# Value stage of a two-layer hybrid decoder step: prompt heads first, nine cache quads between them, the other seven behind with the first output steps

## What was changed

TensorE's order in the stage, ScalarE's and VectorE's to match, and the places in the transfer queue where output weights stand. Value quad 0 still comes ahead of the heads. Quads 1 to 8 stand in them by the table V_AT, which gives for each head the quads ahead of its transposes and those behind; heads 3 and 7 have none. Behind the heads come quads 9 to 12, output step 0, quad 13, output step 1, quads 14 and 15, the last sums of the samples, and output steps 2 and 3. The recurrence of the second half of the features goes behind the softmax of head 0 and the exponentials of the second half of the samples. The first two output weights are issued behind cache quads 28 and 29 (value quads 12 and 13), the other six behind the last one. No operation is added or left out.

```diff
+V_AT = [((1, 2), (3,)), ((4,), ()), ((), (5,)), ((), ()), ((6,), ()), ((7,), ()), ((8,), ()), ((), ())]
...
@@ sync: transfers
             for n in range(20, QUADS):
                 cache_quad(n)
-                if n >= QUADS - 3:
-                    weights_over(n - QUADS + 3)
-            for slot in range(3, W_SLOTS):
+                if n in (28, 29):
+                    weights_over(n - 28)
+            for slot in range(2, W_SLOTS):
                 weights_over(slot)
...
@@ scalar
-            input_roots(1)
...
                     sample_exp(1)
+                    input_roots(1)
...
-                if h == 4:
-                    sample_sums(0)
-                if h == 5:
-                    sample_out(0)
-                if h >= H - 2:
-                    act_hi(h - H + 2, 0, STEP0[OUT_AB])
-                if h == H - 1:
-                    sample_sums(1)
...
-                if h == H - 1:
-                    act_hi(2, 0, STEP0[OUT_AB])
...
+            sample_sums(0)
+            sample_out(0)
+            for l in range(UM - 1):
+                act_hi(l, 0, STEP0[OUT_AB])
+            sample_sums(1)
+            act_hi(UM - 1, 0, STEP0[OUT_AB])
             sample_out(1)
-            act_hi(3, 0, STEP0[OUT_AB])
...
@@ vector
             prompt_softmax(0)
-            recurrence(1)
             prompt_scale(0)
             prompt_softmax(1)
+            sample_scale(1)
+            recurrence(1)
             gated(1)
-            sample_scale(1)
...
-                if h == H - 2:
-                    sample_low(0)
-                if h >= H - 2:
-                    dve_lo(h - H + 2, 0, STEP0[OUT_AB])
-            dve_lo(2, 0, STEP0[OUT_AB])
             prompt_low(H - 1)
+            sample_low(0)
+            for l in range(UM):
+                dve_lo(l, 0, STEP0[OUT_AB])
             sample_low(1)
-            dve_lo(3, 0, STEP0[OUT_AB])
...
@@ tensor
             for h in range(H):
                 f = h % 2
+                first, then = V_AT[h]
                 if h + 1 < H:
                     prompt_scores(h + 1)
                 if h == 2:
                     probabilities(1)
-                if h == 5:
-                    sample_out(0)
-                if h == H - 1:
-                    pe.wait_ge(ybs_ready, 1)
-                    out_step(1)
-                sample_values(2 * h + 1)
-                if h == H - 2:
-                    pe.wait_ge(ya_ready, 1)
-                    out_step(0)
-                if h % 4 == 3:
-                    own_values(h // 4)
+                for n in first:
+                    sample_values(n)
+                if H - 1 in first:
+                    own_values(0)
                 pe.wait_ge(p_ready, h + 1)
...
-                if h + 1 < H:
-                    sample_values(2 * h + 2)
-                else:
-                    sample_out(1)
+                for n in then:
+                    sample_values(n)
                 pe.wait_ge(pt_taken, h + 1)
...
+            sample_out(0)
+            for n in range(9, 13):
+                sample_values(n)
+            pe.wait_ge(ya_ready, 1)
+            out_step(0)
+            sample_values(13)
+            pe.wait_ge(ybs_ready, 1)
+            out_step(1)
+            sample_values(14)
+            sample_values(15)
+            own_values(1)
+            sample_out(1)
             out_step(2)
             out_step(3)
             pe.wait_ge(yb_ready, H)
```

## The program it belongs to

```python
def hybrid_ab_mixer(xn, pos, conv_buf, h0, k_buf, v_buf, w_in, ..., w_out):
    xa, ga, q, k, v = jnp.split(xn @ w_in, [...], axis=-1)
    xc, new_conv = causal_dwconv(xa, conv_buf, conv_w, conv_b)
    h, h_last = rglru(xc, h0, wa, ba, wx, bx, lam)          # linear recurrence
    ya = h * jax.nn.gelu(ga.astype(F32))
    ...
    if k_buf is None:                                       # prompt: 8 heads of 128
        parts = [dilated_group_prompt(q, k, v, w, d) for (w, d) in DILATIONS]
    else:                                                   # samples: the cache and the new rows
        parts = [dilated_group_sample(q, k_all, v_all, w, d, wb) for (w, d) in DILATIONS]
    yb = merge_dilation_groups(parts).reshape(B, L, D_B)
    y = jnp.concatenate([ya, yb], axis=-1).astype(xn.dtype) @ w_out
```

## Where the time went without the edit

| | |
|---|---|
| time, median of 3 runs | 1199.1 us |
| profiled execution, its own time | 1193.88 us |
| its span | 1191.9 us |
| TensorE matmuls (PE) busy | 1096.5 us, 92% |
| VectorE (DVE) busy | 668.2 us, 56% |
| ScalarE (ACT) busy | 534.3 us, 45% |
| GpSimd (POOL) busy | 149.9 us, 13% |
| memory read, written | 218.10 MB, 41.73 MB, 218 GB/s over the span |

### Profiler output for the unedited kernel

One profiled execution on the slowest core, in us unless ns is written; L12 is line 12 of the kernel. 1 busy time (PEld: TensorE's weight loads), 2 busy tenths in 40 slices (PEclk: granted clock), 3 DMA queues, 4 the chain that ended last, 5 costly groups with the idle time before them and its releaser, 6 DMA issues.

```text
span 1191.9 us, 21680 instructions
## 1 busy us (share of the span) xinstructions
PE 1096.5 (92%) x8493; PEld 959.0 (80%) x8493; DVE 668.2 (56%) x953; ACT 534.3 (45%) x874; POOL 149.9 (13%) x204
## 2 busy tenths in 40 slices
PE   4998998767999999999899999999986999999996
PEld 4986877557999999999899865554635999999995
DVE  4568675422456544345996557685766366444333
ACT  5322635223455554334565344453523366553431
POOL 5133000000002220001300411000000003220000
PEclk9998999888999999999999999998996999999998
DMA  9697897798525555553643139899996534554541
GB/s 336 221 336 256 312 346 283 280 351 332 160 91 176 162 169 162 161 171 126 248 160 125 53 117 398 317 386 309 363 352 226 172 106 164 169 162 159 163 137 40
DMA packets 92262, 260.94 MB, mean 219 GB/s; under 512 B 8836, under 2 KB 9860, under 8 KB 91800
## 3 DMA queue, kind: packets, MB, share of 16 engines
q1 hardware_dynamic: 91320, 257.92, 61.7%
q0 software_dynamic: 432, 1.29, 0.4%
q10 hardware_dynamic: 432, 0.65, 0.2%
HBM read 218.10 MB, written 41.73 MB: 218 GB/s over the span
## 4 chain that ended last, share of the span: by engine, by line
PE 81%; DVE 10%; DMA 3%; ACT 3%; issue 2%; SPq 0%; POOL 0%; POOLq 0%; DVEq 0%; ACTq 0%
PE ps L1887 19%; PE ps L1888 19%; PE ps L1889 19%; PE ps L2367 3%; PE ps L2342 3%; PE ps L2370 2%; PE ps L1999 2%; DVE w_lo L1140 2%; DMA kv_a<-in_kv 2%; PE ps L2080 2%; PE ps L2240 2%; DVE rstd L1167 1%; PE ps L2284 1%; PE ps L2247 1%; PE ps L1981 1%
## 5 line engine op out<-in xcount | busy, mean ns | idle before, releaser
L1140 DVE TENSOR_TENSOR w_lo<-w_raw,w_hi 128x1024 fp32r<-128x1024 f32 x232 | 285.3, 1237 | 215.3 <-ACT w_hi L680 214.3
L680 ACT ACTIVATE w_hi<-w_raw 128x1024 fp32r<-128x1024 f32 x232 | 241.8, 1053 | 206.8 <-PE ps L1889 193.9
L1887 PE MATMUL ps<-xin_hi,w_hi 128*128 128x288 f32 x1016 | 308.4, 304 | 25.1 <-DVE w_lo L1140 23.2
L1888 PE MATMUL ps<-xin_lo,w_hi 128*128 128x288 f32 x1016 | 304.9, 300 | 0.0
L1889 PE MATMUL ps<-xin_hi,w_lo 128*128 128x288 f32 x1016 | 304.3, 299 | 0.0
L1887 PEld LDWEIGHTS ps<-xin_hi,w_hi 128*128 128x128 f32 x1016 | 195.0, 192 | 37.4 <-DVE w_lo L1140 20.0
L1888 PEld LDWEIGHTS ps<-xin_lo,w_hi 128*128 128x128 f32 x1016 | 194.0, 191 | 0.8 <-issue 0.2
L1889 PEld LDWEIGHTS ps<-xin_hi,w_lo 128*128 128x128 f32 x1016 | 193.8, 191 | 0.0
L1888 PE MATMUL ps<-hid_lo,w_hi 128*128 128x288 f32 x512 | 152.6, 298 | 0.0
L1889 PE MATMUL ps<-hid_hi,w_lo 128*128 128x288 f32 x512 | 151.9, 297 | 0.0
L1887 PE MATMUL ps<-hid_hi,w_hi 128*128 128x288 f32 x512 | 151.4, 296 | 0.0
(11 more groups left out here) (394 smaller groups left out, 1699.7 us busy)
## 6 DMA issues: line engine op xcount, KB each, us to landing
w_raw<-in_weights SPq DMA_DIRECT2D x232, 512.0 KB, 3.7
cring<-in_C SPq DMA_DIRECT2D x64, 512.0 KB, 6.3
out_Cs<-cring SPq DMA_DIRECT2D x64, 512.0 KB, 6.0
kv_a<-in_kv SPq DMA_DIRECT2D x60, 448.0 KB, 5.5
kv_b<-in_kv SPq DMA_DIRECT2D x60, 448.0 KB, 5.8
out_Cp<-cring SPq DMA_DIRECT2D x8, 512.0 KB, 5.5
kv_w<-in_kv SPq DMA_DIRECT2D x8, 448.0 KB, 5.3
x<-in_x SPq DMA_DIRECT2D x1, 1152.0 KB, 7.5
```

The lines of the kernel that those rows point to most:

```text
L680: act.activation(w_hi[:, l % UM], w_raw[:, l % W_SLOTS], ACT.Copy).then_inc(hi_ready, 1)
L1140: dve.tensor_tensor(w_lo[:, l % W_SLOTS], w_raw[:, l % W_SLOTS], w_hi[:, l % UM], ALU.subtract).then_inc(lo_ready, 1)
L1887: pe.matmul(out, w_hi[:, j, ws], hi, start=start and kk == 0, stop=False)
L1888: pe.matmul(out, w_hi[:, j, ws], lo, start=False, stop=False)
```

## Timing with the edit

Slower: a run takes 0.51% more time than it did.

The changed kernel takes 1202.28 us, the median of 20 runs, and the kernel before 1194.77 us, also the median of 20 (two of its first three runs, 1199.1 and 1199.39 us, lay at the upper end of what it does, 1189.14 to 1199.39 us). The ratio is 1.0051, with a 95% interval of 1.0033 to 1.0069: slower by half a per cent, where 1190.5 us and faster had been forecast. The profiled execution took 1204.95 us with a span of 1203.0 us.

A forecast was written before the change was run, and what follows sets the result against it. The two-quad value ring, its DMA full at 386 GB/s, was taken to bound 200 to 290 us. Step 2 9.7 us earlier, against 1 to 2 us later landing, left about 8.5 us: 1190.5 us, 8 in 10 between 1184 and 1199.

The forecast's parts named there:

- the landing of the last quad: Value-quad ring: heads 3 and 7 free slots later, quad 4 is taken earlier; net 1 to 2 us later.
- output steps 0 and 1 in gaps that leave room: Between the last value quads: both steps stand in gaps of about 5 us that leave over 3 us free.
- an early start: Head 0 no longer waits for the recurrence, so value quad 4 is taken some 3 us earlier.
- what bounds the stage: Between 200 and 290 us: the two-quad ring bounds it, DMA full at 386 GB/s, TensorE busy 6.61 us of 10.
- the work that leaves the end: Behind the last quad's landing: 17.5 us of TensorE work becomes 7.5 us, so output step 2 starts 9.7 us earlier.
- The rival: Eight heads in a row at 7 us, not 5: ring idle about 14 us more, about 1203 us; slower by over 0.5%: 0.08.
- The forecast gain of 8.5 us: Whole kernel: what is left of 9.7 us less at the end after 1 to 2 us of later landing.

## Review

### Why the prediction was wrong

**The main cause.** The change makes the kernel slower, 1202.28 against 1194.77 us (ratio 1.0051, 1.0033 to 1.0069), because the ring that carries the value quads to TensorE is left full and unused for 13.5 us. The ring has two places, and a new quad can be copied only when one has been used. TensorE uses quad 8 at 244.78 us and quad 9 only at 258.28 us, although quad 9 had been asked for at 240.30 us. Between them stand the rest of head 6, head 7, which has no quad, and the turning of the sample output, 16 small matmuls that wait for a copy. The copy of quad 11, which needs the place of quad 9, is asked for at 261.51 us and not at 245.28, and the DMA engines run at 0.32 of their time between 250 and 260 us (0.86 before). With quad 9 put into head 7 and nothing else moved, the ratio to the kernel before was 1.0003 (0.9976 to 1.0029); with the turning moved behind quad 10 and nothing else, 1.0004 (0.9978 to 1.0031); with a quad in each of heads 3 to 7, 0.9987 (0.9961 to 1.0012).

**Wrong: the step that failed is the landing of the last quad.** The prediction entered it as a net 1 to 2 us later: the gaps of heads 3 and 7 on one side, and on the other quad 4, used 3 us earlier. In the profiles the last quad is asked for 17.4 us later (285.96 against 268.57). It named heads 3 and 7, but followed no quad through them, and it counted a turning only behind the last quad. Head 3 has no quad: quad 8 is asked for 6.1 us late, and only 0.6 us late (230.46 against 229.89) with the heads filled. Head 7 has none and the turning of the first half of the samples stands ahead of quad 9, 1.39 us of waiting and 3.60 us of matmuls: quad 11 is asked for 16.2 us late.

**Wrong: output steps 0 and 1 in gaps that leave room.** They were to fit between quads with over 3 us to spare. Step 0 waits 3.55 us for its weight, which is asked for behind quad 12, and runs for 4.9 us, so quad 13 is used 8.4 us after the end of quad 12 (275.79 to 284.21 us) and found there without a wait. With the first two output weights asked for two quads earlier the last copy came 2.2 us earlier, but the time was 1201.74 us, ratio 1.0074 (1.0048 to 1.0100), in four runs: the wait for the weight had become a longer wait for quad 12 (4.3 and not 1.3 us).

**Wrong: an early start was taken for a gain.** Quad 4 was used even 7.4 us earlier (210.95 against 218.36 us), not 3, and quad 6 asked for 7.2 us earlier (212.90 against 220.10). But quad 5 was used at 224.73 us (224.21 before), behind the waits of head 1, and quad 6 only in head 4, at 233.26 us (228.14 before). The DMA share between 220 and 230 us was 0.25 (0.83 before). In a ring of two a copy that lands early gains nothing unless its use is early too.

**Right for the kernel before, and half right for the changed one: what bounds the stage.** The prediction said that the ring and its transfers set the pace, and not TensorE. The ring does: every edit that let a quad be used earlier moved the last copy with it. But in the changed kernel the chain that ended last holds no transfer between 200 and 263 us, where that of before holds four of 29.1 us together. The ring stood full, and the order of the work that empties it set the pace.

**Right: the work that leaves the end.** It said that output step 1, its weight wait and the last head leave the end, worth 9.7 us. From the asking of the last quad to step 2 the kernel before took 25.6 us (268.57 to 294.22) and the changed one 17.7 us (285.96 to 303.66): 7.9 us. The term was there and 1.8 us too large, in the main because it counted the closing work at the durations of before: the last quad took 3.03 us and the turning 3.56 us, where 1.67 and 2.78 had been entered. The later last quad less the shorter end (17.39 less 7.95 us) are the 9.4 us by which step 2 starts later.

**The rival had the time and half of the mechanism.** The strongest other way named was eight heads in a row, a chain over three engines of 7 us each, behind which the ring stands idle, with 1203 us. The ring did stand idle behind the heads. But their products come at 209.42, 219.55, 226.54 and so on to 252.02 us: 10.1 and 7.0 us apart at first, then 5.1 us on average, and 6.1 us over all, between the 7 us of the rival and the 5 us that had been assumed. And the pace of the heads was not the loss: with quads in heads 3 to 7 they are still a row, quad 8 is asked for at 230.46 us (229.89 before), and the time is 1191.86 us. That the number 1203 came out is in part luck.

**The base was high too.** The forecast gain of 8.5 us was taken from 1199.1 us, the median of three runs; from the 1194.77 us of 20 runs the same gain would have given about 1186 us, further off.

**What else was tried.** The change also moved the recurrence of the second half of the features behind the softmax of head 0, and in head 1 TensorE waits 4.09 us for VectorE. With the recurrence put back alone the kernel took 1199.78 us, ratio 1.0029 (0.9986 to 1.0072), TensorE still waited 3.70 us in head 1, and the last quad was asked for 2.5 us earlier: a side cost in the trace, whose worth in time these runs don't tell. With the heads filled, the turning later and the weights earlier together, the last quad was asked for at 270.01 us and step 2 began at 287.33 us in the profile, 6.9 us ahead of the kernel before, and the end took 17.3 us, as in the changed kernel. The ratio was 0.9979 (0.9956 to 1.0003), a smaller gain than 6.9 us would be, and no more than that of the heads filled alone (1191.53 against 1191.86 us); why is open.

**The clock took a part.** In the profile of the changed kernel the granted clock is 0.62 between 250 and 260 us and 0.67 between 260 and 270, where the kernel before has 0.83 in both, and over 200 to 310 us it is 0.81 against 0.89; that is more time at the lower of its two levels, 1.2 and not 2.4 GHz. TensorE had been busy for 8.53, 8.43 and 7.32 us of 10 in the three windows from 220 us on, and for 6.53, 6.95 and 4.79 us before the change. The turning took 3.60 us there and 1.96 us in the kernels that ran it at full clock, and quads 9 and 10 took 3.22 and 2.37 us where a quad at full clock takes 1.74: together about 3.7 us more between quad 8 and the copy of quad 12, which is next in the chain. Whether the new order causes the lower clock, or only the time at which the work fell, no run here separates. The clock is not all of the loss. With the turning moved alone the mean clock of the runs was that of the changed kernel (0.960 and 0.961), and the mean time was 1196.1 us against 1201.0. But it can be a good part of it: the three runs of the changed kernel at a mean clock of 0.964 took 1196.68 to 1198.06 us, and four of the kernel before at the same clock 1194.52 to 1196.66 us, about 2 us apart where the medians are 7.5 us apart. The Trainium skill, "TensorE: Matmul & The Clock Gate", section "HAM oscillation — how this bites in real kernels", says that matmuls in bursts between waits for transfers run at the lower clock again and again. The trace agrees for quad 11, which follows a wait of 5.91 us for its transfer and takes 3.21 us. The turning of 3.60 us stands behind a wait of only 1.39 us, for a copy of ScalarE.

### What to carry to other kernels

Where a ring of few buffers bounds a stage, write down for each buffer when it lands and when it is used in the new order, and look for stretches without a use that are longer than a transfer. Here there were two, in a stage whose transfers bring a quad about every 5 us: 13.8 us, which only used up a head start of 7.4 us, and 13.5 us, which delayed all that came behind. Work that needs nothing from the ring belongs between uses, where it can, and not ahead of a buffer that has landed. What a shorter end saves (7.9 us) is to be set against the delay of the last copy (17.4 us).

### What was not expected of the hardware

The same 16 small matmuls of the turning took 1.96 us and 3.60 us, and the same quad 1.74 and 3.22 us, according to the granted clock of the moment (0.62 between 250 and 260 us of the changed kernel, where the long ones stand), in a stage in which TensorE is idle for three tenths of the time from 200 to 300 us.

Runs of one kernel differ by 10 us, and the clock goes with them. The kernel before took 1186.51 us at a mean clock of 0.973 and 1198.62 us at 0.959, and the changed kernel 1194.74 us at 0.966 and 1204.95 us at 0.958. So the three first runs of the kernel before (1193.4 to 1199.39 us) were too few to set a forecast of half a per cent against.
